# Two transformer layers on one core: the first GEMM of the MLP with high and low activation halves in one 512-column operand, and two sets of four PSUM banks

## The chip, the cores and the metric

The kernel runs on one core of a Trainium2 chip. The time is that of one execution on the device, in microseconds, as the median of several runs. The profile is of a single execution, recorded by the hardware.

## The reference

256 tokens of width 2048 pass through two different layers in fp32. The first layer is an RMS norm, a token mixing (sliding-window attention, gated linear attention and stick-breaking attention side by side), a residual, and then the MLP that the change is about. The second layer has windowed attention, a multi-scale pool and gated branches. What matters here:

```
def squared_relu_mlp(h, w1, w2):
    return jnp.square(jax.nn.relu(h @ w1)) @ w2
...
h = rmsnorm(x, norm_mlp[l])
x = x + squared_relu_mlp(h, w_mlp_in[l], w_mlp_out[l])
```

`w_mlp_in` is 2048 x 8192 and `w_mlp_out` 8192 x 2048.

## The kernel before

**Split operands.** Every GEMM operand, weight or activation, is split into a high part of a shorter float type (fp32r, written by a copy) and a low part (the value less its high part). A product is the sum of three matmuls: high by high, high by low, low by high. Activations lie transposed, as chunks of 128 features by 256 tokens: `x_hi`, `x_lo` (operand "X"), `y_hi`, `y_lo` ("Y"), and "M" for the last GEMM.

**Subs.** All weights come as subs of 256 rows by up to 512 columns (two chunks, `SUB`). SP loads a sub into one of 8 `raw` slots (L552), ScalarE copies it to `w_hi` (L975), VectorE subtracts for `w_lo` (L1213), and TensorE multiplies it; `w_hi` and `w_lo` have 4 slots. ScalarE and VectorE run 3 subs ahead of TensorE. TensorE waits for `lo_ready` before a sub and raises `used` after it.

**Two forms of GEMM.** In the straight form (L635) 128 tokens of the activation are the weights of the array and 512 columns of w move; the result has tokens on its partitions. In the turned form (L618) 128 columns of w are the array's weights and 256 tokens of an activation move; the result is transposed and can be the next GEMM's operand. There each sub has 2 chunks x 4 cuts x 3 matmuls of 256 columns, and two cuts share a PSUM bank.

**Phases.** P1 is the first layer's projections and mixing, P2 the MLP, P3 to P5 the second layer. P2 has four turns of 64 subs. A turn computes 2048 hidden columns: blocks 0 to 3 ("up0" to "up3") are the turned GEMM with operand Y, 8 subs each; blocks 4 to 7 ("down0" to "down3") are the straight GEMM with operand X and add to the residual. PSUM is two tensors of four banks: G (two halves of two banks), in which the GEMM blocks alternate, and S, for the transposes and small products of the stages. TensorE's code of P2 is unrolled; that of the others is a loop of four turns.

**Stages.** Other work is put at slots of the sub sequence by the list of `stage(...)` calls, with the number of semaphore steps on each engine. Each engine runs its stages in that order, after the sub of the slot plus its lead. After up block b, ScalarE writes Relu of G to `hid` (L1142), VectorE squares it in place (L1433), ScalarE copies it to `x_hi` (L1145) and VectorE subtracts for `x_lo` (L1437). After a down block, VectorE adds G, scaled, to the residual (L1460) and multiplies by the final gain (L1466), and ScalarE takes sums of squares (L1158), whose elementwise results are thrown away. During P2 VectorE also forms a matrix-vector product for the second layer (`ada_acc`, L1226) and stage `res_T` ahead of P2 transposes the residual into Y.

Of the kernel before, what the change touches and what calls it, by code (L numbers as in the profile page):

```python
# [119 lines left out]

IN2_TURNED = [2, 4, 4, 4, 4, 4, 4, 4, 4]
# [121 lines left out]
for _j in range(4):  # L243
    stage("P2", 8 * _j + 7, f"up{_j}", A=1, D=1)
    stage("P2", 8 * _j + 8, f"hid{_j}", A=1, D=1)
# [83 lines left out]
def done(e, name, turn=None):  # L329
    return step(e, name, BASE[name][2][e], turn)  # L330


def program(nc, t, out):
# [4 lines left out]
    with ctx:  # L338
# [19 lines left out]
        x_hi, at = put("X_hi", at, [P, KC, TOK], f32r)  # L358
        x_lo, at = put("X_lo", at, [P, KC, TOK], f32r)
# [12 lines left out]
        y_hi, _ = put("Y_hi", Y_AT, [P, KC, TOK], f32r)  # L372
        y_lo, _ = put("Y_lo", Y_AT + 16 * KB, [P, KC, TOK], f32r)
# [82 lines left out]
        OPER = {"X": (x_hi, x_lo), "Y": (y_hi, y_lo), "M": (m_hi, m_lo)}  # L456

# [70 lines left out]
        def chunked(tile):  # L528

            return tile[:, :, :].rearrange("p a (c q) -> p (a c) q", q=TOK)  # L530

# [71 lines left out]
        def _(pe):  # L603
# [3 lines left out]
            def gemm(s, loop, slot, row_, turned=0):  # L607
# [23 lines left out]
                for c in range(SUB):  # L631
                    for tt in range(NT):
                        tok = slice(P * tt, P * (tt + 1))
                        for k, (a, w) in enumerate(((hi, w_hi), (hi, w_lo), (lo, w_hi))):
                            ins = nc.tensor.matmul(G[:, bank, tt, 0:n], a[:, c0 + c, tok], w[:, s % SPLIT, c, 0:n],  # L635
                                                   start=first and c == 0 and k == 0,
                                                   stop=last and c == SUB - 1 and k == 2)
                ins.then_inc(used, 1)
# [36 lines left out]
            def loop_waits(phase, s, i):  # L675

                if phase == "P2":
                    b = s // 8
                    if s in (0, 5, 6):
                        pe.wait_ge(dve_side, i * TURN["P2"]["D"] + step("D", "up0", 0) - {0: 4, 5: 3, 6: 1}[s])  # L680
                    if s in (7, 8):
                        pe.wait_ge(dve_side, step("D", "up0", 0, i))
                    if b in (2, 3) and s % 8 == 0:
                        pe.wait_ge(act_side, done("A", f"up{b - 2}", i))
                    if b in (4, 5) and s % 8 == 0:
                        pe.wait_ge(act_side, done("A", f"up{b - 2}", i))
                    if b == 4 and s % 2 == 0:
                        pe.wait_ge(dve_side, done("D", f"hid{(s % 8) // 2}", i))
                    if b in (6, 7) and s % 8 == 0:
                        pe.wait_ge(dve_side, step("D", f"down{b - 6}", 2, i))  # L690
# [14 lines left out]
            def main(s, loop, slot, phase=None, i=None, local=None):  # L705
# [7 lines left out]
                elif phase == "P2":  # L713
                    loop_waits(phase, local, i)
                    b, p = local // 8, local % 8
                    gemm(s, loop, slot, ("Y" if b < 4 else "X", SUB * p, (b + 1) % 2, NW, p == 0, p == 7), 4 if b < 4 else 0)
# [9 lines left out]
            def turn_chunks(name, src, chunks, i=None, gain=None):  # L726
# [3 lines left out]
                for k in range(len(chunks) // 2):  # L730
# [7 lines left out]
                    for c in range(2):  # L738
                        f = src(chunks[2 * k + c])
                        for tt in range(NT):  # L740
                            ins = swap(S[:, k % 4, TOK * c + P * tt:TOK * c + P * (tt + 1)], f(tt))
# [960 lines left out]
```

## Time and profile before

| | us |
|---|---|
| median of 3 runs (lowest, highest) | 1726.42 (1726.27, 1726.49) |
| the profiled execution | 1727.31 |
| its span, first to last instruction | 1725.3 |
| PE busy | 1702.7 (99%) |
| DVE busy | 1058.1 (61%) |
| ACT busy | 827.2 (48%) |
| mean granted clock of PE | 0.998 |

Engines are PE (TensorE), DVE (VectorE), ACT (ScalarE), POOL (GpSimd) and SP, which issues transfers; PEld is PE's loading of array weights, which overlaps its matmuls. A granted clock of 1.00 is 2.4 GHz. Successive matmuls overlap in the records, so the length of one is not what it costs; the distance from one start to the next is. A busy share says nothing of who is waited for: that is read from the waits.

### The profile page before, as it was taken

How to read it: one execution, taken by the hardware profiler on the slowest of the kernel's cores; microseconds unless marked ns; L12 is line 12 of the kernel's file. 1: busy time of each engine (PE TensorE's matmuls, PEld its weight loads, DVE VectorE, ACT ScalarE, POOL GpSimd, SP SyncE). 2: the span in 40 equal slices, each digit the busy share in tenths (PEclk: the TensorE clock that was granted, in tenths of full speed). 3: DMA queues.
4: the chain of work that ended last, by engine and by line, in shares of the span. 5: the costliest groups of instructions: out<-in, count | busy, mean ns of one | idle time of the engine just before them, and what ended most of it. 6: DMA issues, size and time to landing. Idle time of an engine off the chain costs nothing. (4 is left out here: it accounts for less than half of the span.)

```text
span 1725.3 us, 29026 instructions
## 1 busy us (share of the span) xinstructions
PE 1702.7 (99%) x11193; PEld 1543.8 (89%) x11193; DVE 1058.1 (61%) x1105; ACT 827.2 (48%) x1075; POOL 20.0 (1%) x39
## 2 busy tenths in 40 slices
PE   9999999999999999999999999999999999999997
PEld 6888888789998999889988998799999999999986
DVE  4544546556777777777776777775565544545554
ACT  6445564545445544544455445444444545444442
POOL 1000000000000000000000000000000000000000
PEclk9999999999999999999999999999999999999999
DMA  8642545466777678777777777665546665565562
GB/s 302 192 147 69 192 147 157 137 209 232 278 268 268 228 273 277 261 253 252 271 256 256 280 253 250 220 210 171 172 147 184 195 185 186 184 185 185 175 202 75
DMA packets 170546, 361.61 MB, mean 210 GB/s; under 512 B 10891, under 2 KB 15307, under 8 KB 170192
## 3 DMA queue, kind: packets, MB, share of 16 engines
q1 hardware_dynamic: 168416, 352.63, 62.2%
q0 software_dynamic: 2032, 7.56, 1.3%
q8 instruction: 75, 1.23, 0.3%
q14 instruction: 23, 0.19, 0.0%
HBM read 358.00 MB, written 2.15 MB: 209 GB/s over the span
## 5 line engine op out<-in xcount | busy, mean ns | idle before, releaser
L1213 DVE TENSOR_TENSOR w_lo<-raw,w_hi 128x1024 fp32r<-128x1024 f32 (+2 forms) x576 | 689.3, 1209 | 516.7 <-ACT w_hi L975 514.9
L975 ACT ACTIVATE w_hi<-raw 128x1024 fp32r<-128x1024 f32 (+2 forms) x576 | 595.4, 1046 | 589.8 <-PE G L618 331.5
L618 PE MATMUL G<-Y_hi,w_hi 128*128 128x256 f32 x2080 | 584.6, 281 | 1.0 <-DVE Y_lo L1313 1.0
L618 PE MATMUL G<-Y_hi,w_lo 128*128 128x256 f32 x2080 | 580.7, 279 | 0.0
L618 PE MATMUL G<-Y_lo,w_hi 128*128 128x256 f32 x2080 | 579.9, 279 | 0.0
L618 PEld LDWEIGHTS G<-Y_hi,w_hi 128*128 128x128 f32 x2080 | 391.0, 188 | 2.5 <-DVE Y_lo L1313 1.2
L618 PEld LDWEIGHTS G<-Y_lo,w_hi 128*128 128x128 f32 x2080 | 391.1, 188 | 1.2 <-issue 1.0
L618 PEld LDWEIGHTS G<-Y_hi,w_lo 128*128 128x128 f32 x2080 | 390.9, 188 | 0.0
L635 PE MATMUL G<-w_hi,X_hi 128*128 128x512 f32 (+2 forms) x992 | 384.4, 388 | 0.0
L635 PE MATMUL G<-w_hi,X_lo 128*128 128x512 f32 (+2 forms) x992 | 379.8, 383 | 0.0
L635 PE MATMUL G<-w_lo,X_hi 128*128 128x512 f32 (+2 forms) x992 | 379.6, 383 | 0.0
L635 PEld LDWEIGHTS G<-w_hi,X_hi 128*128 128x128 f32 x992 | 186.4, 188 | 39.5 <-issue 3.8
L635 PEld LDWEIGHTS G<-w_hi,X_lo 128*128 128x128 f32 x992 | 186.3, 188 | 36.8
L635 PEld LDWEIGHTS G<-w_lo,X_hi 128*128 128x128 f32 x992 | 186.5, 188 | 35.8 <-issue 0.7
L1226 DVE SCALAR_TENSOR_TENSOR ada_acc<-ada_w,c_silu,ada_acc 128x768 f32<-128x768 f32 x120 | 121.3, 1011 | 0.0
L618 PE MATMUL G<-X_hi,w_hi 128*128 128x256 f32 x256 | 72.4, 283 | 0.0
L618 PE MATMUL G<-X_lo,w_hi 128*128 128x256 f32 x256 | 72.4, 283 | 0.0
L618 PE MATMUL G<-X_hi,w_lo 128*128 128x256 f32 x256 | 72.4, 283 | 0.0
L635 PE MATMUL G<-w_hi,M_hi 128*128 128x512 f32 x128 | 49.8, 389 | 0.0
L635 PE MATMUL G<-w_lo,M_hi 128*128 128x512 f32 x128 | 49.8, 389 | 0.0
L635 PE MATMUL G<-w_hi,M_lo 128*128 128x512 f32 x128 | 49.8, 389 | 0.0
L618 PEld LDWEIGHTS G<-X_hi,w_lo 128*128 128x128 f32 x256 | 49.1, 192 | 0.0
(271 smaller groups left out, 1015.2 us busy)
## 6 DMA issues: line engine op xcount, KB each, us to landing
raw<-in_w_in SPq DMA_DIRECT2D x144, 512.0 KB, 4.4
raw<-in_w_mlp_in SPq DMA_DIRECT2D x128, 512.0 KB, 5.4
raw<-in_w_mlp_out SPq DMA_DIRECT2D x128, 512.0 KB, 6.6
ada_w<-in_w_ada SPq DMA_DIRECT2D x64, 768.0 KB, 4.7
raw<-in_w_out SPq DMA_DIRECT2D x64, 512.0 KB, 4.2
raw<-in_w_merge SPq DMA_DIRECT2D x64, 512.0 KB, 4.3
raw<-in_w_branch_attn SPq DMA_DIRECT2D x16, 512.0 KB, 4.0
raw<-in_w_branch_pool SPq DMA_DIRECT2D x16, 512.0 KB, 4.3
```

Source lines behind the costliest of these rows:

```text
L618: ins = nc.tensor.matmul(G[:, bank, j // 2, TOK * (j % 2):TOK * (j % 2 + 1)], w[:, s % SPLIT, c, cut], a[:, c0 + c, :], start=first and c ...
L635: ins = nc.tensor.matmul(G[:, bank, tt, 0:n], a[:, c0 + c, tok], w[:, s % SPLIT, c, 0:n], start=first and c == 0 and k == 0, stop=last and ...
L975: nc.scalar.activation(w_hi[:, s % SPLIT, :, 0:n], raw[:, k, :, 0:n], ACT.Copy).then_inc(hi_ready, 1)
L1213: nc.vector.tensor_tensor(w_lo[:, s % SPLIT, :, 0:n], raw[:, k, :, 0:n], w_hi[:, s % SPLIT, :, 0:n], ALU.subtract).then_inc(lo_ready, 1)
L1226: nc.vector.scalar_tensor_tensor(a, w, cs[:, v:v + 1], a, ALU.mult, ALU.add).then_inc(ada_free, 1)
```

## The change

The high and low half of each activation chunk now lie next to each other (`X_pair`, `Y_pair`: chunk, half, token), so that 512 columns can move at once. In the up blocks `gemm_pair` takes the place of the turned form: for each chunk and cut one matmul moves both halves against `w_hi` into a whole bank, and one moves the high half against `w_lo` into the bank's left 256 columns. A block so needs four banks: up0 and up2 use S, up1 and up3 use G. Its eviction first copies the right halves to `right` (the memory of `x_nf`), then VectorE adds the left halves (first step), and then writes the larger of the sum and 0, times the sum, to `hid` (second step). The down blocks use the token banks 2, 3 (in S) and then 0, 1 (in G). ScalarE's discarded squares go to `hid` instead of S, the transposes of `res_T3` go to G instead of S, the product after the last down block to the other half of G, and TensorE's waits follow the new banks.

```diff
+O_BANK = [2, 3, 0, 1]
...
-    stage("P2", 8 * _j + 7, f"up{_j}", A=1, D=1)
+    stage("P2", 8 * _j + 7, f"up{_j}", A=1, D=2)
     stage("P2", 8 * _j + 8, f"hid{_j}", A=1, D=1)
...
-        x_hi, at = put("X_hi", at, [P, KC, TOK], f32r)
-        x_lo, at = put("X_lo", at, [P, KC, TOK], f32r)
+        x_pair, at = put("X_pair", at, [P, KC, 2, TOK], f32r)
+        x_hi, x_lo = x_pair[:, :, 0, :], x_pair[:, :, 1, :]
...
-        y_hi, _ = put("Y_hi", Y_AT, [P, KC, TOK], f32r)
-        y_lo, _ = put("Y_lo", Y_AT + 16 * KB, [P, KC, TOK], f32r)
+        y_pair, _ = put("Y_pair", Y_AT, [P, KC, 2, TOK], f32r)
+        y_hi, y_lo = y_pair[:, :, 0, :], y_pair[:, :, 1, :]
...
+        def token_bank(bank, tt):
+
+            return G[:, bank, tt, :] if bank < 2 else S[:, 2 * (bank - 2) + tt, :]
+
+        def turn_bank(name, k):
+
+            return G[:, 1, k, :] if name == "res_T3" else S[:, k % 4, :]
+
+        S_BANKS = [S[:, k, :] for k in range(4)]
+        G_BANKS = [G[:, k // 2, k % 2, :] for k in range(4)]
...
+        right = x_nf[:, :, :].rearrange("p a (c q) -> p (a c) q", q=TOK)
+
+        def halves_of(four, k):
+
+            banks = S[:, :, :] if four is S else G[:, :, :, :].rearrange("p a b q -> p (a b) q")
+            return banks[:, :, TOK * k:TOK * (k + 1)]
...
                         tok = slice(P * tt, P * (tt + 1))
                         for k, (a, w) in enumerate(((hi, w_hi), (hi, w_lo), (lo, w_hi))):
-                            ins = nc.tensor.matmul(G[:, bank, tt, 0:n], a[:, c0 + c, tok], w[:, s % SPLIT, c, 0:n],
+                            ins = nc.tensor.matmul(token_bank(bank, tt)[:, 0:n], a[:, c0 + c, tok], w[:, s % SPLIT, c, 0:n],
                                                    start=first and c == 0 and k == 0,
                                                    stop=last and c == SUB - 1 and k == 2)
+                ins.then_inc(used, 1)
...
+            def gemm_pair(s, loop, slot, lhs, c0, banks, first, last):
+
+                pe.wait_ge(lo_ready, count(s, loop, 1))
+                both = PAIR[lhs]
+                for c in range(SUB):
+                    for j, bank in enumerate(banks):
+                        cut = slice(P * j, P * (j + 1))
+                        nc.tensor.matmul(bank, w_hi[:, s % SPLIT, c, cut],
+                                         both[:, c0 + c, :, :].rearrange("p a q -> p (a q)"),
+                                         start=first and c == 0, stop=False, skip_group_check=True)
+                        ins = nc.tensor.matmul(bank[:, 0:TOK], w_lo[:, s % SPLIT, c, cut], both[:, c0 + c, 0, :],
+                                               start=False, stop=last and c == SUB - 1, skip_group_check=True)
                 ins.then_inc(used, 1)
...
                 if phase == "P2":
                     b = s // 8
-                    if s in (0, 5, 6):
-                        pe.wait_ge(dve_side, i * TURN["P2"]["D"] + step("D", "up0", 0) - {0: 4, 5: 3, 6: 1}[s])
-                    if s in (7, 8):
-                        pe.wait_ge(dve_side, step("D", "up0", 0, i))
-                    if b in (2, 3) and s % 8 == 0:
-                        pe.wait_ge(act_side, done("A", f"up{b - 2}", i))
-                    if b in (4, 5) and s % 8 == 0:
-                        pe.wait_ge(act_side, done("A", f"up{b - 2}", i))
+                    if s == 0:
+                        pe.wait_ge(dve_side, step("D", "down1", 2, i - 1) if i else done("D", "res_T2"))
+                    if i == 0 and s in (6, 7):
+                        pe.wait_ge(dve_side, step("D", "res_T3", s - 5))
+                    if s == 8:
+                        pe.wait_ge(dve_side, step("D", "down3", 2, i - 1) if i else done("D", "res_T3"))
+                    if s in (16, 24, 32, 48):
+                        pe.wait_ge(dve_side, step("D", f"up{0 if s == 16 else 1 if s == 24 else 2 if s == 32 else 3}", 1, i))
                     if b == 4 and s % 2 == 0:
                         pe.wait_ge(dve_side, done("D", f"hid{(s % 8) // 2}", i))
-                    if b in (6, 7) and s % 8 == 0:
-                        pe.wait_ge(dve_side, step("D", f"down{b - 6}", 2, i))
...
-                    gemm(s, loop, slot, ("Y" if b < 4 else "X", SUB * p, (b + 1) % 2, NW, p == 0, p == 7), 4 if b < 4 else 0)
+                    if b < 4:
+                        gemm_pair(s, loop, slot, "Y", SUB * p, (S_BANKS, G_BANKS)[b % 2], p == 0, p == 7)
+                    else:
+                        gemm(s, loop, slot, ("X", SUB * p, O_BANK[b - 4], NW, p == 0, p == 7))
...
-                            ins = swap(S[:, k % 4, TOK * c + P * tt:TOK * c + P * (tt + 1)], f(tt))
+                            ins = swap(turn_bank(name, k)[:, TOK * c + P * tt:TOK * c + P * (tt + 1)], f(tt))
...
-                    fold(G[:, 1, 0, 0:2 * KC], 0, 2 * KC)
+                    fold(G[:, 0, 0, 0:2 * KC], 0, 2 * KC)
 
                     for _ in range(WARM_UP[2]):
-                        nc.tensor.matmul(G[:, 1, 1, :], mats[:, C_ONES, :], norm_f[:, 0:NW], start=True, stop=True)
...
-                    nc.scalar.activation(hid[:, :, :], G[:, (b + 1) % 2, :, :], ACT.Relu).then_inc(act_side, 1)
+                    nc.scalar.activation(right[:, :, :], halves_of((S, G)[b % 2], 1), ACT.Copy).then_inc(act_side, 1)
                 elif name[:3] == "hid":
                     b = int(name[3:])
+                    act.wait_ge(dve_side, done("D", f"up{b}", i))
                     nc.scalar.activation(x_hi[:, 4 * b:4 * b + 4, :], chunked(hid), ACT.Copy).then_inc(act_side, 1)
...
-                        junk = S[:, 3, :] if k < 2 else src
+                        junk = hid[:, tt, :] if k < 2 else src
                         nc.scalar.activation(junk, src, ACT.Square, scale=D_MODEL ** -0.5,
...
                     dve.wait_ge(act_side, done("A", name, i))
-                    nc.vector.tensor_tensor(hid[:, :, :], hid[:, :, :], hid[:, :, :], ALU.mult).then_inc(dve_side, 1)
+                    nc.vector.tensor_tensor(right[:, :, :], halves_of((S, G)[int(name[2:]) % 2], 0), right[:, :, :],
+                                            ALU.add).then_inc(dve_side, 1)
+                    dve.wait_ge(dve_side, step("D", name, 1, i))
+                    nc.vector.scalar_tensor_tensor(chunked(hid), right[:, :, :], 0.0, right[:, :, :],
+                                                   ALU.max, ALU.mult).then_inc(dve_side, 1)
...
-                        nc.vector.scalar_tensor_tensor(x[:, tt, c], G[:, (n + 1) % 2, tt, :], stat[:, 44 + tt:45 + tt],
+                        nc.vector.scalar_tensor_tensor(x[:, tt, c], token_bank(O_BANK[n], tt), stat[:, 44 + tt:45 + tt],
                                                        x[:, tt, c], ALU.mult, ALU.add).then_inc(dve_side, 1)
```

TensorE where P2 begins, before. L605 transposes residual chunks; the rows after it are the first matmuls of up0, out<-operands and the shape that moves.

```order
L605 MATMUL S<-mats,x_res 128x128 x8
L618 MATMUL G<-Y_hi,w_hi 128x256
L618 MATMUL G<-Y_lo,w_hi 128x256
L618 MATMUL G<-Y_hi,w_lo 128x256
L618 MATMUL G<-Y_hi,w_hi 128x256
L618 MATMUL G<-Y_lo,w_hi 128x256
L618 MATMUL G<-Y_hi,w_lo 128x256
```

The same place in the changed kernel.

```order
L626 MATMUL G<-mats,x_res 128x128 x8
L668 MATMUL S<-Y_pair,w_hi 128x512
L671 MATMUL S<-Y_pair,w_lo 128x256
L668 MATMUL S<-Y_pair,w_hi 128x512
L671 MATMUL S<-Y_pair,w_lo 128x256
```

Three rows for a cut became two, and the outputs moved from G to S, those of the transposes from S to G.

VectorE where up0 ends, before. L1213 is the split of a sub, L1433 and L1437 are the block's stages, and the rows REGISTER_ALU, which compute semaphore values, are part of the loop.

```order
L1226 SCALAR_TENSOR_TENSOR ada_acc<-ada_w,c_silu,ada_acc 128x768
L483 ISA x2
L1432 REGISTER_ALU
L1433 TENSOR_TENSOR hid<-hid 128x1024
L1212 REGISTER_ALU
L1213 TENSOR_TENSOR w_lo<-raw,w_hi 128x1024
L483 REGISTER_ALU
L1436 REGISTER_ALU
L1437 TENSOR_TENSOR X_lo<-hid,X_hi 128x1024
L1212 REGISTER_ALU
L1213 TENSOR_TENSOR w_lo<-raw,w_hi 128x1024
```

The same place in the changed kernel; L1250 is the split of a sub.

```order
L1263 SCALAR_TENSOR_TENSOR ada_acc<-ada_w,c_silu,ada_acc 128x768
L497 ISA x2
L1469 REGISTER_ALU
L1470 TENSOR_TENSOR x_nf<-S,x_nf 128x1024
L1472 REGISTER_ALU
L1473 SCALAR_TENSOR_TENSOR hid<-x_nf 128x1024
L1249 REGISTER_ALU
L1250 TENSOR_TENSOR w_lo<-raw,w_hi 128x1024
L497 REGISTER_ALU
L1477 REGISTER_ALU
L1478 TENSOR_TENSOR X_pair<-hid,X_pair 128x4x256
```

Two instructions with a wait between them stand where the square stood, ahead of the split of the fourth sub of the next block; the rest keeps its place.

## Rows read from the trace of the kernel before

**Rows 1.** The page: span, and busy time, share and count of each engine
```profile
span 1725.3 us, 29026 instructions
PE 1702.7 (99%) x11193; PEld 1543.8 (89%) x11193; DVE 1058.1 (61%) x1105; ACT 827.2 (48%) x1075; POOL 20.0 (1%) x39
```

**Rows 2.** Waits of PE from 395 to 1125 us: total, times, longest
```profile
PE S L605 <- DVE y_n L1302: 2.0, 1, 2.0
PE S L605 <- DVE x_res L1430: 1.0, 1, 1.0
PE G L618 <- DVE Y_lo L1313: 1.0, 1, 1.0
```

**Rows 3.** PE by form, whole span: busy us, mean ns of one
```profile
L618 PE MATMUL G<-Y_hi,w_hi 128*128 128x256 f32 x2080 | 584.6, 281 | 1.0 <-DVE Y_lo L1313 1.0
L635 PE MATMUL G<-w_hi,X_hi 128*128 128x512 f32 x928 | 365.4, 394 | 0.0
```

**Rows 4.** Stretches of the MLP, turns 1 and 2; columns as in the fence
```profile
core 0: us, PE busy (x) PEld busy (x) DVE busy (x) ACT busy (x) POOL busy (x), PEclk, DMA share, GB/s
405.68:495.36 89.68, 89.68 (x771) 89.68 (x770) 63.31 (x60) 42.05 (x46) 0.00 (x0) 1.00 0.74 257
495.36:582.42 87.06, 87.06 (x386) 72.08 (x385) 64.91 (x65) 42.92 (x58) 0.00 (x0) 1.00 0.75 264
582.42:672.03 89.61, 89.61 (x770) 89.60 (x768) 64.25 (x60) 42.02 (x46) 0.00 (x0) 1.00 0.76 261
672.03:759.09 87.06, 87.06 (x386) 72.07 (x385) 64.92 (x65) 42.92 (x58) 0.00 (x0) 1.00 0.75 263
```

**Rows 5.** PE in the timeline: start us, length us, instruction; one stretch per kind
```profile
452.08 0.28 PE L618 MATMUL G<-Y_lo,w_hi 128*128 128x256 f32 x1
452.20 0.28 PE L618 MATMUL G<-Y_hi,w_lo 128*128 128x256 f32 x1
...
1401.98 0.28 PE L618 MATMUL G<-X_hi,w_hi 128*128 128x256 f32 x1
1402.10 0.28 PE L618 MATMUL G<-X_lo,w_hi 128*128 128x256 f32 x1
```

**Rows 6.** PE alone: P1 256-column block, then P4 operands X, Y
```profile
67.79:74.99 7.20, 7.20 (x63) 1.00 0.74 251
1399.11:1422.15 23.04, 23.04 (x195) 1.00 0.62 184
1422.15:1467.38 45.23, 45.23 (x387) 1.00 0.60 186
```

**Rows 7.** DVE and ACT in the timeline after an up block ends
```profile
451.82 1.23 DVE L1433 TENSOR_TENSOR hid<-hid 128x1024 f32<-128x1024 f32 x1 [1.54 <-ACT hid L1142]
452.97 1.22 DVE L1213 TENSOR_TENSOR w_lo<-raw,w_hi 128x1024 fp32r<-128x1024 f32 x1
454.10 1.01 DVE L1226 SCALAR_TENSOR_TENSOR ada_acc<-ada_w,c_silu,ada_acc 128x768 f32<-128x768 f32 x1
455.03 1.22 DVE L1437 TENSOR_TENSOR X_lo<-hid,X_hi 128x1024 fp32r<-128x1024 f32 x1
456.17 1.22 DVE L1213 TENSOR_TENSOR w_lo<-raw,w_hi 128x1024 fp32r<-128x1024 f32 x1
...
450.76 1.03 ACT L1142 ACTIVATE hid<-G 128x1024 f32<-128x1024 f32 x1 [1.74 <-PE G L618]
```

**Rows 8.** DVE by form, whole span
```profile
L1556 DVE TENSOR_TENSOR sig<-G,sig 128x1024 f32<-128x1024 f32 x4 | 4.9, 1224 | 2.7 <-PE G L618 2.7
L1358 DVE SCALAR_TENSOR_TENSOR soft<-probs,soft 128x1536 f32<-128x1536 f32 x2 | 3.5, 1750 | 0.0
```

**Rows 9.** ACT by form, 405 to 1115 us
```profile
L1158 ACT ACTIVATE S<-x_res 128x512 f32<-128x512 f32 x32 | 19.3, 603 | 43.9 <-DVE x_res L1460 43.4
L1158 ACT ACTIVATE x_nf<-x_nf 128x512 f32<-128x512 f32 x31 | 19.0, 615 | 0.0
```

**Rows 10.** Waits of ACT and of the load queue, 405 to 1113 us
```profile
ACT w_hi L975 <- PE G L618: 154.3, 92, 1.7
ACT w_hi L975 <- PE G L635: 135.0, 84, 1.7
...
SPq L552 <- DVE w_lo L1213: 228.6, 128, 7.8
```

More of the change, by code:

```diff
@@ L456, in program @@
         OPER = {"X": (x_hi, x_lo), "Y": (y_hi, y_lo), "M": (m_hi, m_lo)}
+        PAIR = {"X": x_pair, "Y": y_pair}
+        def token_bank(bank, tt):
[4 more added lines that the diff above has]
+        G_BANKS = [G[:, k // 2, k % 2, :] for k in range(4)]
         raw_in = [sem(f"raw_in{k}") for k in range(RAW)]
@@ L780, in stages @@
                     pe.wait_ge(dve_side, step("D", "down2", 2, QUARTERS - 1))
-                    fold(G[:, 1, 0, 0:2 * KC], 0, 2 * KC)
+                    fold(G[:, 0, 0, 0:2 * KC], 0, 2 * KC)
                     for _ in range(WARM_UP[2]):
-                        nc.tensor.matmul(G[:, 1, 1, :], mats[:, C_ONES, :], norm_f[:, 0:NW], start=True, stop=True)
+                        nc.tensor.matmul(G[:, 0, 1, :], mats[:, C_ONES, :], norm_f[:, 0:NW], start=True, stop=True)
                     return
@@ L986, in halves @@
                         act.wait_ge(used, OUT_AT - len(ALL) + c // SUB + 1)
-                    src = S[:, k % 4, :].rearrange("p (c q) -> p c q", c=2)
+                    src = turn_bank(name, k).rearrange("p (c q) -> p c q", c=2)
                     if gain is None:
@@ L1235, in halves @@
                     c = chunks[2 * k]
-                    src = S[:, k % 4, :].rearrange("p (c q) -> p c q", c=2)
+                    src = turn_bank(name, k).rearrange("p (c q) -> p c q", c=2)
                     if gain is None:
@@ L1290, in stages @@
                     dve.wait_ge(pe_side, done("P", name))
-                    nc.vector.tensor_copy(ada_v[:, 0, :], G[:, 1, 0, 0:KC])
-                    nc.vector.scalar_tensor_tensor(ada_v[:, 1, :], G[:, 1, 0, KC:2 * KC], 1.0, pre_g[:, :],
+                    nc.vector.tensor_copy(ada_v[:, 0, :], G[:, 0, 0, 0:KC])
+                    nc.vector.scalar_tensor_tensor(ada_v[:, 1, :], G[:, 0, 0, KC:2 * KC], 1.0, pre_g[:, :],
                                                    ALU.add, ALU.mult).then_inc(dve_side, 1)
```

## The prediction

> **What bounds the kernel now.** I read the page first. PE is busy for 1702.7 of 1725.3 us, DVE for 61% and ACT for 48% [rows 1], so the first question is whether anything but TensorE's own pace counts. The waits of PE answer it for the part that the change touches: from 395 to 1125 us there are three, 4.0 us together, and all lie where a phase begins; none is inside the four turns of the MLP [rows 2]. A busy PE is not PE at its peak, however, and the mean of one matmul (281 and 394 ns [rows 3]) overlaps the next one, so it can't be used as a price. The price is the step from start to start, which I take from stretches that begin and end with a run of one kind. The first GEMM of a turn ("up", L618) issues 4 blocks x 8 subs x 24 = 768 matmuls that move 256 columns, and takes 89.61 us from its first start to that of the next GEMM: 116.7 ns each. The second GEMM ("down", L635) issues 384 that move 512 columns, in 87.06 us: 226.7 ns each [rows 4]. (The count in brackets has up to three more, which were in flight at the edge.) The granted clock is 1.00 there, the 2.4 GHz level, so 256 columns stream in 106.7 ns and 512 in 213.3, by division. What is left is a surcharge of 10.0 ns per matmul in the up GEMM and 13.3 in the down GEMM. Both GEMMs move 768 x 256 columns per turn; the up GEMM is dearer by 2.55 us only because it cuts them into twice as many instructions. That surcharge is what bounds the gain.
>
> **What the surcharge depends on.** Two more stretches separate length from operand. In P1 one block moves 256 columns of w: 60 matmuls in 7.20 us, 120.0 ns. In P4 the X operand moves in 256 columns: 192 in 23.04 us, 120.0 ns. The Y operand in the same phase: 384 in 45.23 us, 117.8 ns [rows 6]; single starts show the same pace, 0.12 us apart [rows 5]. So w moving pays 13.3 at 256 columns and 13.3 at 512: the surcharge is one per matmul and does not grow with the length. And Y moving pays less than w or X: 10.0 in P2, 11.1 in P4. Why Y is cheaper the rows don't say.
>
> **The change part by part.** Moved columns. Per chunk and 128 weight columns three matmuls of 256 columns become one of 512 (both halves of Y against w_hi) and one of 256 (the high half against w_lo): the same 768 columns, one instruction fewer. Per turn that is 4 blocks x 8 subs x 2 chunks x 4 cuts = 256 triples, in four turns 1024 matmuls and 1024 weight loads fewer. A triple costs 3 x 116.7 = 350.0 ns. The new 256-column one keeps its own row, 116.7 ns. For the 512-column one no row exists with Y moving. Bounds: with Y's surcharge 213.3 + 10.0 = 223.3; the row of the same length is 226.7. I take 223.3, since the length showed no part in the surcharge and the operand did. The pair is then 340.0 ns, 10.0 less, and 1024 x 10.0 = 10.2 us. At the dear end both members pay 13.3 (346.7, 3.3 less, 3.4 us in all). At the cheap end, the weight load of the 256-column matmul has a 512-column stream to hide behind, and its surcharge vanishes: 223.3 + 106.7 = 330.0, 20.5 us. The 226.7 row has just that much time for its load and pays 13.3 all the same, so that end is far off.
>
> The Trainium skill, "TensorE: Matmul & The Clock Gate", section "Back-to-back issue gap", gives a warm matmul its columns over 2.4 GHz and a fixed 2.5 ns. By that rule 1024 instructions fewer would be an estimated 2.6 us. This trace has a fixed part too, but of 10.0 to 13.3 ns [rows 4, 6], so the sum goes by the rows.
>
> Eviction of an up block. Before: ACT 1.03 us (Relu out of PSUM), DVE 1.23 (square), ACT hid to X_hi, DVE 1.22 (X_lo) [rows 7]. After: the same ACT instruction as a copy of the right halves, DVE adds the left halves out of PSUM, then DVE does max and multiply in one, then as before. The add has the shape of the gate product out of PSUM, 1.22 us; the second takes the square's place, at 1750 x 1024/1536 = 1167 ns by the nearest row up to 1.23 [rows 8]. So DVE gains one instruction of 1.22 us per block, 16 in all, 19.6 us of busy time. Its load in an up stretch rises from 64.25 of 89.61 us [rows 4] to 69.1 of an expected 87.0, 80%. It costs nothing as long as w_lo stays ahead of PE. At the block end near 450.5 (405.68 plus two blocks of 22.4) subs 0 to 2 of the next block are already split. w_lo of sub 3 ends at 452.97 + 1.22 = 454.2 and PE wants it three subs of 2.80 us later, at 458.9. Now it ends at 455.4 and is wanted at 458.7 (subs of 2.72): 3.3 us to spare. w_lo of sub 4 ends at 457.4, now at 458.6, wanted at 461.4: 2.8 us to spare, the smallest margin. Then the lag is worked off, since DVE needs 1.22 to 2.2 us per sub of 2.72. I add nothing.
>
> Waits of PE. Block 0 of a turn now writes S, whose last reader is the DVE of down1, and block 1 writes G, last read for down3: both ended long before (down1 two blocks earlier, down3 during block 0). Blocks 2 and 3 wait for the add of blocks 0 and 1, a whole block of 21.8 us after it. The waits of s = 5 to 8 shrink to those of the first turn. The two places where PE does wait, 1.0 us ahead of the MLP and 2.0 + 1.0 after it [rows 2], keep their chains; res_T3 turns into G instead of S. Nothing either way.
>
> Scratch of ACT. In the down blocks the discarded squares go to hid in SBUF instead of S: 603 against 615 ns [rows 9], 12 ns twice per block, beside 87 us of PE work except after the last block: 0.02 us.
>
> Transfers. ACT waits for PE and for no transfer, and the load queue waits for w_lo (free slots), 228.6 us in all [rows 10]. Consumption rises by 3% in the up stretches from 261 GB/s [rows 4], with a down stretch already at 264 GB/s and no wait. Nothing.
>
> Down GEMM. X_hi and X_lo are interleaved too; its matmuls keep their form. 0, though an address could matter as little or as much as Y against X did: 3.3 ns x 1536 is 5.1 us either way, which I hold unlikely since each slice stays contiguous and as aligned as before.
>
> Sum: the profiled execution took 1727.31 us for a span of 1725.3. Span 1725.3 - 10.2 = 1715.1, that execution 1717.1; the median of the runs shown, 1726.42, lies 0.89 lower, so **1716.2 us**.
>
> **Rivals.**
> A. The 512-column matmul pays what every 512-column row pays, 226.7. Pair 343.4, 6.6 ns less, 6.8 us in all: 1719.6. For it: all rows of that length agree. Against: its neighbours' moving operand is w.
> B. The surcharge goes with the address pattern, and the new order of two writes per bank loses Y's advantage: 346.7, 3.4 us, 1723.0. For it: Y paid 11.1 in P4, so its 10.0 isn't fixed.
> C. The change gives no time because the third matmul was hidden anyway: pair 350, 1726.4. Against: the down GEMM runs the same columns in 2.55 us less per turn.
> D. Slower: DVE's second instruction makes w_lo of sub 4 late after every up block. It decides from 2.8 us of lag beyond my sum, for instance if the add out of four strided PSUM banks took 4.0 us instead of 1.2. Each further us costs 16; at 3.8 us of lag PE loses 16 - 10.2 = 6 us net: 1732. Against: all 128x1024 DVE rows are at 1.22 to 1.23, out of PSUM or not [rows 7, 8].
> E. More than forecast, towards the cheap end: 1710.
>
> **How the numbers follow.** Forecast 0.47 (with values between it and A, such as 11.1 each: 342.2, 8.0 us), A 0.25, B 0.11, C 0.04, D 0.07, E 0.06. What can be told from no change is 0.2%, 3.5 us: B falls just inside it, at 3.4, so most of B and C are "same". Faster: 0.47 + 0.25 + 0.06 and a third of B, 0.82; same 0.11; slower 0.07. The range reaches from 3 us beyond the forecast, 1713.2, over A to B with a little behind it, 1723.4; outside are C, D and most of E, 0.17.
>
> **What would show it.** The up stretch of turns 2 to 4 from first start to the next GEMM's: 512 matmuls in 87.0 us (forecast), 87.9 (A), 88.8 (B), 89.6 (C); down stretches unchanged at 87.06; starts alternately 0.22 and 0.12 us apart; no wait of PE on w_lo between 405 and 1113; DVE busy some 5 us more per up stretch, its two new rows near 1.2 us; ACT's square into hid at 0.61. The forecast is wrong if the down stretch moves, if P3 or P4 (Y and X moving, line otherwise untouched) change pace through the new layout, or if PE shows waits on DVE inside the MLP.

## The result and the profile after

The changed kernel takes 1724.05 us (median of 20 runs) against 1727.03 for the kernel before on the same chips: a ratio of 0.9983, 95% interval 0.9977 to 0.9989. That is 3.0 us, less than 0.2%: small, but the interval excludes no change. It is under a third of the 10.2 us that were forecast, and 1724.05 lies just outside the range, whose dear end was 1723.4. The profiled execution's span fell from 1725.3 to 1721.9 us. Two more comparisons gave 0.9986 (0.9977 to 0.9995) and 0.9982 (0.9973 to 0.9991).

The stretches of the MLP show where the 3.4 us of span come from. The columns are those of [rows 4], whose rows these answer; turns 1 and 2 of the changed kernel:

```profile
405.31:494.15 88.84, 88.84 (x516) 78.76 (x514) 66.64 (x63) 41.71 (x46) 0.00 (x0) 1.00 0.75 256
494.15:581.20 87.05, 87.05 (x386) 72.07 (x385) 65.94 (x66) 42.80 (x58) 0.00 (x0) 1.00 0.76 264
581.20:669.97 88.77, 88.77 (x514) 78.67 (x512) 67.59 (x63) 41.68 (x46) 0.00 (x0) 1.00 0.77 265
669.97:757.02 87.05, 87.05 (x386) 72.07 (x385) 65.95 (x66) 42.79 (x58) 0.00 (x0) 1.00 0.74 263
1395.33:1418.37 23.04, 23.04 (x195) 23.04 (x194) 10.94 (x9) 9.92 (x12) 0.00 (x0) 1.00 0.61 186
1418.37:1463.60 45.23, 45.23 (x387) 45.23 (x385) 22.91 (x19) 21.71 (x23) 0.00 (x0) 1.00 0.58 185
```

An up stretch went from 89.61 to 88.77 us, 0.84 us per turn and 3.4 in four turns; the down stretches (87.05) and P4's X and Y stretches [rows 6] are what they were. 88.77 us over 256 pairs is 346.8 ns for a long and a short matmul, where three short ones had cost 350.0 and 340.0 was forecast. The starts, from the timeline of TensorE in the changed kernel:

```profile
581.56 0.40 PE L668 MATMUL S<-Y_pair,w_hi 128*128 128x512 f32 x1
581.79 0.28 PE L671 MATMUL S<-Y_pair,w_lo 128*128 128x256 f32 x1
581.91 0.40 PE L668 MATMUL S<-Y_pair,w_hi 128*128 128x512 f32 x1
582.14 0.28 PE L671 MATMUL S<-Y_pair,w_lo 128*128 128x256 f32 x1
```

After a long matmul the next start is 0.23 us away, after a short one 0.12, and a pair repeats every 0.35. None of it is waiting. TensorE's waits from 395 to 1125 us are the three of [rows 2], with the same lengths:

```profile
PE S L626 <- DVE y_n L1339: 2.0, 1, 2.0
PE G L626 <- DVE x_res L1467: 1.0, 1, 1.0
PE G L639 <- DVE Y_pair L1350: 1.0, 1, 1.0
```

VectorE after the same block end as in [rows 7] (timeline of the changed kernel):

```profile
451.03 1.23 DVE L1470 TENSOR_TENSOR x_nf<-G,x_nf 128x1024 f32<-128x1024 f32 x1 [1.51 <-ACT x_nf L1178]
452.29 1.23 DVE L1473 SCALAR_TENSOR_TENSOR hid<-x_nf 128x1024 f32<-128x1024 f32 x1
453.44 1.22 DVE L1250 TENSOR_TENSOR w_lo<-raw,w_hi 128x1024 fp32r<-128x1024 f32 x1
454.57 1.01 DVE L1263 SCALAR_TENSOR_TENSOR ada_acc<-ada_w,c_silu,ada_acc 128x768 f32<-128x768 f32 x1
455.50 1.22 DVE L1478 TENSOR_TENSOR X_pair<-hid,X_pair 128x1024 fp32r<-128x1024 f32 x1
456.64 1.22 DVE L1250 TENSOR_TENSOR w_lo<-raw,w_hi 128x1024 fp32r<-128x1024 f32 x1
```

Both new instructions take 1.23 us, and the split of the fifth sub ends at 457.9, with TensorE's need at some 461. The engines around TensorE kept out of its way, as expected, and the whole question is what a matmul costs.

### The profile page after: what moved, and what is told of

It reads as the page before. It is cut to its first block and busy times, and to the rows that moved or that the text cites. A ratio compares the mean times of both kernels' runs of the same rounds, so it can differ in the third digit from the quotient of the medians.

```text
span 1721.9 us, 26992 instructions
## 1 busy us (share of the span) xinstructions
PE 1697.4 (99%) x10169; PEld 1498.5 (87%) x10169; DVE 1075.4 (62%) x1121; ACT 825.3 (48%) x1075; POOL 20.0 (1%) x39
## 5 line engine op out<-in xcount | busy, mean ns | idle before, releaser
L1250 DVE TENSOR_TENSOR w_lo<-raw,w_hi 128x1024 fp32r<-128x1024 f32 (+2 forms) x576 | 688.6, 1208 | 495.9 <-ACT w_hi L1011 494.8
L656 PE MATMUL G<-w_hi,X_pair 128*128 128x512 f32 (+2 forms) x1472 | 449.9, 384 | 2.0 <-DVE w_lo L1250 1.5
L639 PE MATMUL G<-Y_pair,w_hi 128*128 128x256 f32 x2112 | 376.7, 281 | 1.0 <-DVE Y_pair L1350 1.0
L639 PEld LDWEIGHTS G<-Y_pair,w_hi 128*128 128x128 f32 x2112 | 322.9, 188 | 3.4 <-issue 1.9
L656 PEld LDWEIGHTS G<-w_hi,X_pair 128*128 128x128 f32 x1472 | 272.7, 188 | 59.3 <-issue 5.8
L639 PE MATMUL G<-Y_pair,w_lo 128*128 128x256 f32 x1056 | 295.3, 280 | 0.0
L656 PE MATMUL G<-w_lo,X_pair 128*128 128x512 f32 (+2 forms) x736 | 280.0, 380 | 0.0
L639 PEld LDWEIGHTS G<-Y_pair,w_lo 128*128 128x128 f32 x1056 | 198.4, 188 | 0.0
L668 PE MATMUL S<-Y_pair,w_hi 128*128 128x512 f32 x512 | 178.0, 390 | 0.0
L668 PE MATMUL G<-Y_pair,w_hi 128*128 128x512 f32 x512 | 177.8, 390 | 0.0
L656 PE MATMUL S<-w_hi,X_pair 128*128 128x512 f32 x512 | 158.3, 389 | 0.0
L671 PE MATMUL G<-Y_pair,w_lo 128*128 128x256 f32 x512 | 144.4, 282 | 0.0
L668 PEld LDWEIGHTS G<-Y_pair,w_hi 128*128 128x128 f32 x512 | 96.1, 188 | 20.1
L671 PEld LDWEIGHTS G<-Y_pair,w_lo 128*128 128x128 f32 x512 | 96.8, 189 | 0.0
```

Source lines behind the costliest of these rows:

```text
L639: ins = nc.tensor.matmul(G[:, bank, j // 2, TOK * (j % 2):TOK * (j % 2 + 1)], w[:, s % SPLIT, c, cut], a[:, c0 + c, :], start=first and c ...
L656: ins = nc.tensor.matmul(token_bank(bank, tt)[:, 0:n], a[:, c0 + c, tok], w[:, s % SPLIT, c, 0:n], start=first and c == 0 and k == 0, stop ...
L668: nc.tensor.matmul(bank, w_hi[:, s % SPLIT, c, cut], both[:, c0 + c, :, :].rearrange("p a q -> p (a q)"), start=first and c == 0, stop=Fal ...
L671: ins = nc.tensor.matmul(bank[:, 0:TOK], w_lo[:, s % SPLIT, c, cut], both[:, c0 + c, 0, :], start=False, stop=last and c == SUB - 1, skip_ ...
L1250: nc.vector.tensor_tensor(w_lo[:, s % SPLIT, :, 0:n], raw[:, k, :, 0:n], w_hi[:, s % SPLIT, :, 0:n], ALU.subtract).then_inc(lo_ready, 1)
```

## The experiments

Of eighteen runs sixteen are edits of the changed kernel or of the one before, and two (e11, e16) are the changed kernel repeated. "Long" is a matmul that moves 512 columns, "short" one of 256. Most verdicts rest on one number of a profile, the length of a stretch from its first start to the next stretch's. For the up and down stretches of turns 2 to 4 it repeats to 0.1 us within a run and between the three profiles of the changed kernel; the stretches of P3 and P4 do not always (see under e15 to e17). Whole times of single runs are named only where they add something. The diffs are abridged to what was edited.

**1. Is it the banks? Three short matmuls in the new banks.**

```diff
-  matmul(bank, w_hi[cut], both[c, both halves])
+  matmul(bank[:, 0:256],   w_hi[cut], both[c, high])
+  matmul(bank[:, 256:512], w_hi[cut], both[c, low])
   matmul(bank[:, 0:256],   w_lo[cut], both[c, high])
```

> The changed kernel with one edit: in the up blocks the 512-column matmul is cut into two of 256 columns (high half into the bank's left, low half into its right), so the three short matmuls of the kernel before are back, in the new banks and the new layout. Theory 'length' (a short matmul that moves Y pays 10.0 ns beside short ones, and loses that beside a long one): 768 matmuls per turn at 116.7 ns, the up stretch takes 89.6 us again. Theory 'banks' (a new bank with every cut, or another half of it, costs the 3.3 ns): 120.0 ns each, 92.2 us.

TensorE in the second up stretch (us, PE busy and count, clock, transfers):

```profile
583.58:673.18 89.60, 89.60 (x769) 1.00 0.75 260
```

89.60 us: new banks, new layout and new eviction leave a short matmul at 116.7 ns. The price lies in the long one and its mix with the short.

**2. What does a long matmul cost when Y moves? All long.**

```diff
-  matmul(bank[:, 0:256], w_lo[cut], both[c, high])
+  matmul(bank, w_lo[cut], both[c, both halves])
```

> The changed kernel with one edit: the matmul against w_lo moves both halves too (512 columns; the product low by low is added to what is computed), so all matmuls of the up blocks are long. Theory 'every long matmul pays 13.3': 512 per turn at 226.7 ns, 116.1 us per up stretch. Theory 'the long one pays 10 and the short one beside it 16.7': 223.3 ns, 114.3 us.

```profile
611.62:731.09 119.47, 119.47 (x514) 1.00 0.59 202
```

233.3 ns each. Neither theory had that: the long matmul pays not 10.0 and not 13.3 but 20.0 ns above its 213.3. With Y moving, the surcharge doubled with the length.

**3. Does a short one get its price back among its like? Long ones first.**

```diff
-  for c: for cut: long(c, cut); short(c, cut)
+  for c: for cut: long(c, cut)
+  for c: for cut: short(c, cut)
```

> The changed kernel with one edit: within a sub all eight 512-column matmuls come first, then all eight of 256 columns. Theory 'length' (the neighbour decides): the short ones, now among themselves, are back at 116.7 and a pair costs 343.3, 87.9 us per up stretch against 88.77 in the changed kernel. Theory 'weights' (what makes short ones cheap is that two in a row have the same array weights or come from both halves of Y): 346.7, 88.8 us as in the changed kernel.

```profile
583.60:673.42 89.82, 89.82 (x514) 1.00 0.76 262
```

350.9 ns for a long and a short, close to the sum of the unmixed 233.3 and 116.7. Both theories missed. Alternating the two is worth 4 ns per pair; why it is worth anything no run shows.

**4. Is it the address? Y 32 bytes lower, in the kernel before.**

```diff
-  Y_AT = (room - 64 - 32 * KB) // 32 * 32
+  Y_AT = (room - 64 - 32 * KB) // 32 * 32 - 32
```

> The kernel before with one edit: Y lies 32 bytes lower in SBUF (the start address has the remainder 0 by 64, as X and w have, where it had 32). Theory 'address' (Y moves cheaper than X because of where it starts): the up stretch goes from 116.7 to 120.0 ns per matmul, 92.2 us against 89.6, and the whole run is some 10 us longer in the MLP. Theories 'length', 'banks' and 'weights': no change, 89.6 us.

```profile
584.56:676.71 92.15, 92.15 (x769) 1.00 0.72 254
...
1437.56:1483.64 46.08, 46.08 (x386) 1.00 0.57 182
```

92.15 us where 89.60 had been, and Y in P4 at 120.0 ns (46.08 us) instead of 117.8. The whole run took 1745.29 us against 1727.36 for the kernel before beside it: 18 us for a shift of 32 bytes. Y had been cheaper than w and X because it started at another place, not because it was Y.

**5 to 8. Whose address counts, and how?** In the changed kernel: Y alone lower by 32, everything but Y higher by 32, X (and the tiles behind it) higher by 32 with w in place, Y lower by 16.

```diff
e5  Y_AT = (...) // 32 * 32 - 32
e6  raw, at = put("raw", 32, ...)
e7  x_pair, at = put("X_pair", at + 32, ...)
e8  Y_AT = (...) // 32 * 32 - 32, and Y starts 16 bytes into its tile
```

> The changed kernel with one edit: Y lies 32 bytes lower, so that its start address has the remainder 0 by 64, as X and w have. Theory 'address, two tariffs' (by the runs so far: remainder 32 costs 10.0 ns per 256 moved columns, so 10.0 and 20.0; remainder 0 costs 13.3 per matmul at either length): the steps are 226.7 and 120.0, the pair stays at 346.7 and the up stretch at 88.8 us, while P3 and P4 get slower (Y at 120.0, 46.08 us per 384 in P4 against 45.23). Theory 'the long one always pays 20 with Y moving': 233.3 and 120.0, 90.5 us.

> The changed kernel with one edit: all tiles of the lower part (raw, w_hi, w_lo, the residual, X and all behind) start 32 bytes higher, Y stays. w, X and Y now all have the remainder 32 by 64. Theory 'own address': w moving in 512 columns goes from 226.7 to 233.3 ns in the down stretches (89.6 us against 87.06), P1 and P5, and X moving in 256 columns goes from 120.0 to 116.7 in P4 (22.4 us against 23.03). Theory 'difference to the array weights' address' (operands with the same remainder as the weights pay 13.3): w and X keep 226.7 and 120.0, and Y, which now agrees with w, goes to 120.0 in P3 and P4.

> The changed kernel with one edit: X and all small tiles behind it start 32 bytes higher; w stays at the remainder 0 by 64. Theory 'own address of what moves': P4's X stretches take 22.4 us in place of 23.03 (4 of them: 2.5 us), the down stretches, in which X is the array's weights and w moves, stay at 87.06, and the run is some 2.5 us shorter than the changed kernel. Theory 'either operand': the down stretches get longer, up to 89.6 us.

> The changed kernel with one edit: Y starts 16 bytes lower, with the remainder 16 by 64. Theory 'off or on' (any start that is no multiple of 64 splits the reads the same way): as with the remainder 32, 233 and 117 ns for the long and the short matmul, 88.8 us, P4's Y stretches 45.2 us. Theory 'by degree' (the remainder 32 is special): other steps, from 226.7 up to 240 for the long one.

TensorE of e5, second up and down stretch:

```profile
583.52:673.96 90.44, 90.44 (x514) 1.00 0.75 258
673.96:761.02 87.06, 87.06 (x386) 1.00 0.74 263
```

Of e6, the first up stretch, then the same two as of e5, and an X stretch of P4:

```profile
405.28:494.11 88.83, 88.83 (x515) 1.00 0.74 256
581.18:671.62 90.44, 90.44 (x514) 1.00 0.75 260
671.62:758.68 87.06, 87.06 (x386) 1.00 0.75 261
1406.59:1429.63 23.04, 23.04 (x194) 1.00 0.60 182
```

Of e7, the same three:

```profile
589.34:678.10 88.76, 88.76 (x513) 1.00 0.76 261
678.10:767.70 89.60, 89.60 (x387) 1.00 0.73 257
1411.37:1433.77 22.40, 22.40 (x195) 1.00 0.60 187
```

Of e8, the second up stretch and a Y stretch of P4:

```profile
581.30:670.06 88.76, 88.76 (x514) 1.00 0.76 265
1418.52:1464.10 45.58, 45.58 (x387) 1.00 0.55 184
```

e6 puts w and X at another remainder, and nothing of theirs changes: down 87.06, X in P4 23.04. What changes is Y, which agrees with them now: the up stretches of turns 2 to 4 go to 90.44, as in e5, where Y was moved to them. So the price does not follow an operand's own address but how the address of what moves stands to that of the array's weights. e7 completes it: X alone off by 32 makes the short matmuls in which it moves cheaper (116.7 instead of 120.0) and the long ones in which it is the array's weights dearer (233.3 instead of 226.7). In e8 the pair stayed at 346.7 ns but as 225.0 and 121.7 from start to start, and P4's short Y matmuls went to 118.7 ns: neither theory of e8 has both.

One stretch does not obey. In turn 1 of e6 the up stretch took 88.83 us, with the same instructions and the same addresses as the later ones at 90.44 (in e5 it took 90.5 like the others). Addresses alone do not fix the price; what the engine did before has a part in it, and that shows again in P3 and P4 below.

e5's pair costs 353.3 ns. The theory of two tariffs (346.7) missed, while 'the long one always pays 20 with Y moving' had just this sum, 233.3 + 120.0. Whether its long matmul is right is for the next run to say.

**9. A long matmul with Y moving where the addresses agree.** The edits of 2 and of e5 together.

> Two edits to the changed kernel: the matmul against w_lo moves both halves (all 512 columns, as in the run of that kind before), and Y lies 32 bytes lower, so that Y and w have the same remainder by 64. Theory 'remainders of the two operands' (a run of long matmuls costs 226.7 ns each where they agree and 233.3 where they differ, whichever operand moves): 226.7 ns, 116.1 us per up stretch against 119.47 with Y at the other remainder. Theory 'Y moving in 512 columns costs more, wherever it lies': 233 ns or more, 119.5 us.

```profile
609.74:725.79 116.05, 116.05 (x514) 1.00 0.62 208
```

226.7 ns, as the rule of remainders had it and as in every long row of the trace before. So 'the long one always pays 20 with Y moving' falls, though it had e5's sum: the unmixed prices are 226.7 and 120.0 where the addresses agree, and their alternating mix costs 353.3, which is 6.7 more than its parts.

**10. How much does VectorE's second instruction have to spare?**

```diff
-  scalar_tensor_tensor(hid, right, 0.0, right, max, mult)
+  the same, four times, each waiting for the one before it
```

> The changed kernel with the last VectorE instruction of each up block's eviction (max and multiply, some 1.2 us) done four times instead of once, 3.7 us more per block. Theory 'margin of 2.8 us' (as the prediction worked it out): TensorE now waits for w_lo of the fourth or fifth sub after each up block, some 0.9 us each, 16 times, 14 us in all. Theory 'VectorE is not on the path at all': no wait, the time of the changed kernel. Theory 'the changed kernel's second VectorE instruction already costs': some 3.7 us per block, 59 us.

VectorE's four instructions after a block end, TensorE's waits in this kernel, 405 to 1113 us, and its second turn:

```profile
452.72 5.01 DVE L1476 SCALAR_TENSOR_TENSOR hid<-x_nf 128x1024 f32<-128x1024 f32 x4
...
PE S L656 <- DVE w_lo L1250: 2.6, 8, 0.4
PE G L668 <- DVE w_lo L1250: 1.9, 8, 0.2
PE S L668 <- DVE w_lo L1250: 0.9, 4, 0.2
...
584.30:675.02 90.72, 89.86 (x514) 1.00 0.72 249
675.02:763.30 88.28, 87.63 (x386) 1.00 0.76 271
```

The turn is 3.2 us longer, 0.8 per block (14 us in all were expected, 12.7 measured). The four instructions took 5.01 us, 3.8 more than the one, so 3.0 us per block cost nothing, near the margin of 2.8 us that was worked out; the one instruction that the change adds costs nothing. The waits came as twenty short ones, 5.4 us together, and not as sixteen of 0.9: since successive matmuls overlap in the records, the idle time shown is less than the distance that the starts lose.

**11, 12, 15 to 17. Putting the rule to use.** In P4 X moves (short matmuls), in P1 and P2 X is the array's weights (long): one and the same place cannot serve both. e12 gives P4 an operand 32 bytes higher over the same memory; e15 and e17 also move what lies behind, M among it, by 64 and by 128 bytes in all instead of 32. e11 and e16 are the changed kernel again.

```diff
+  z_pair, at = put("Z_pair", X_AT + 32, [P, KC, 2, TOK], f32r)   # P4's operand
+  at += 32       # e15 only; 96 in e17
```

> The changed kernel, timed on the same chip beside the kernel before and the next one: about 3 us faster than before (0.9983), up stretch 88.77 us, P4's X stretch 23.03 and its Y stretch 45.23 us.

> The changed kernel with one edit: in P4, where X moves in 256 columns, the operand lies 32 bytes higher than in P1 and P2, where it is the array's weights and w moves in 512. Theory 'remainders of the two operands' (short alone: 116.7 where they differ, 120.0 where they agree; long alone: 226.7 where they agree): the down stretches stay at 87.06 us, the four X stretches of P4 take 22.4 us instead of 23.03, 2.5 us less in all, and perhaps 1.7 us more where Y's stretches go from 45.23 to 44.8. So 2.5 to 4.2 us faster than the changed kernel, 5.5 to 7.2 faster than before. Theory 'chance of the whole arrangement': P4 unchanged.

> The kernel with P4's X operand 32 bytes higher, and all tiles behind it 64 bytes higher than in the changed kernel instead of 32, so that M (the array's weights in P5, w moves in 512 columns) has w's remainder again. In the run without this, P5's 384 matmuls took 233.3 ns instead of 226.7. Theory 'remainders': P5 is back at 226.7, 2.5 us less; P4 keeps its 4.2 us; together some 4.2 us faster than the changed kernel and 7 faster than before, ratio 0.996. Theory 'the loss in P5 has another cause': 1722.9 as it was.

> The changed kernel once more, beside the kernel before and the arrangement with P4's X and all behind it moved: 3 us faster than before; about 4.2 us slower than that arrangement by theory 'remainders', 1.8 us by the theory that P5's loss has another cause.

> The kernel with P4's X operand 32 bytes higher, and all tiles behind it 128 bytes higher than in the changed kernel (M's start address has the remainder 0 by 128, as w's). Theory 'remainders by 128': P5 is back at 226.7 ns per matmul, 87.0 us for its 384, P4 keeps 116.7 ns; some 2.5 us faster than with 64 bytes, 4.2 us faster than the changed kernel, 1719.7 us, ratio to before 0.9957. Theory 'any move of M costs': P5 stays at 233.4, 1722.2.

| kernel | us (median) | ratio to before, interval |
|---|---|---|
| e11, changed kernel | 1724.73 | 0.9986 (0.9977 to 0.9995) |
| e12, P4's X +32 | 1722.90 | 0.9973 (0.9963 to 0.9982) |
| e16, changed kernel | 1724.69 | 0.9982 (0.9973 to 0.9991) |
| e15, and the rest +64 | 1722.20 | 0.9972 (0.9962 to 0.9982) |
| e17, and the rest +128 | 1722.41 | 0.9971 (0.9960 to 0.9983) |

P4 of e12, its X and Y stretch, and P5:

```profile
1395.06:1417.46 22.40, 22.40 (x195) 1.00 0.59 186
1417.46:1462.26 44.80, 44.80 (x387) 1.00 0.57 188
1619.06:1708.42 89.36, 89.36 (x385) 1.00 0.39 130
```

The same of e17, and ahead of them the 936 short Y matmuls from the end of P3 into P4:

```profile
1285.62:1396.05 110.43, 110.43 (x938) 1.00 0.57 182
1396.05:1418.66 22.61, 22.61 (x194) 1.00 0.61 187
1418.66:1463.89 45.23, 45.23 (x386) 1.00 0.55 186
1622.19:1711.55 89.36, 89.36 (x386) 1.00 0.38 130
```

In e12 P4 gave 3.8 us (four X stretches of 0.63 and three Y stretches of 0.43), and P5 took 2.5 back: its 384 long matmuls, with M as the array's weights, went from 226.7 to 233.3 ns. The net came to 1.8 us in the medians, where 2.5 to 4.2 were expected. In e15 and e17 P5 was expected back at 226.7, and stayed at 233.3, with M 64 and 128 bytes off: both missed, and the rule of remainders with them. The medians are about 2 us under the changed kernel and 5 under the one before, though the intervals of these and of the changed kernel overlap.

e17 shows one thing more. Its profiled execution took 1725.48 us, the longest of seven (median 1722.41), and in it the short matmuls of P3 and P4, X and Y alike, went at 117.8 ns. In the profiles of e12 and e15, with X and Y at the same places, they went at 116.7 (109.39, 22.40 and 44.80 us): 3.2 us less in all. In the changed kernel, e16's profile has 110.43 us for the same 936 where the two others have 109.39. So there are two paces for the same instructions at the same addresses, and the one that a stretch has holds for hundreds of matmuls. And Y's pace in P4 depends on the stretches beside it: it fell from 117.8 to 116.7 in e12 although neither Y nor w had moved.

**13, 14, 18. How regular is the rule?** e13: grouped order with agreeing addresses. e14: X higher by 16 bytes, what lies behind it by 64. e18: Y lower by 96 bytes, so that it stands 64 bytes off w by a period of 128.

> The changed kernel with two edits: within a sub all long matmuls come before all short ones, and Y has the same remainder by 64 as w (0). Theory 'like neighbours pay the unmixed price' (226.7 and 120.0): 346.7 per pair, 88.8 us per up stretch, against 353.3 and 90.44 in the alternating order with the same remainders. Theory 'a mix costs more in any order': 90 us or more.

> The changed kernel with one edit: X starts 16 bytes higher (remainder 16), all behind it 64 higher, so that only X changes its remainder. Theory 'only equal or unequal counts': the down stretches go to 233.3 ns, 89.6 us, as with X 32 bytes higher, and P4's X to 116.7. Theory 'by degree' (Y at 16 had steps of 225.0 and 121.7 in the pair, and 118.7 for short ones in P4): the down stretches lie between 86.4 and 89.6 us, P4's X at some 118.7.

> The changed kernel with one edit: Y lies 96 bytes lower, so that its start has w's remainder by 64 but not by 128. Theory 'remainders by 128': as where they differ, the pair 346.7 ns (88.8 us per up stretch), P4's Y stretches at 44.8 to 45.6 us. Theory 'remainders by 64' for matmuls in which Y moves: the pair 353.3 (90.4 us), P4's Y 46.08 us.

The up stretch of e13; a down stretch and P4's X of e14; of e18 the up stretch, 80 us of the short Y matmuls at the end of P3, and P4's Y:

```profile
582.07:671.43 89.36, 89.36 (x514) 1.00 0.76 262
```

```profile
678.13:767.72 89.59, 89.59 (x387) 1.00 0.73 258
1411.16:1433.56 22.40, 22.40 (x194) 1.00 0.62 192
```

```profile
584.53:674.98 90.45, 90.45 (x514) 1.00 0.75 259
1295.00:1375.00 80.00, 80.00 (x681) 1.00 0.57 182
1426.68:1470.22 43.54, 43.54 (x386) 1.00 0.57 191
```

e13 costs 349.1 ns per pair, between the two theories. In e14, 16 bytes act on X as 32 did. e18 answers neither theory cleanly: the pair is at 353.3, as where the addresses agree, while P4's short Y matmuls fell to 113.4 ns, the cheapest of all. Yet at the end of P3 the same matmuls of Y against w took 117.8 ns (some 679 in 80 us), and dropped to 113.4 only after the first X stretch. So neither 64 nor 128 is simply the period, and here too the pace depends on what ran before.

## Why the prediction missed, step by step

The step that failed is the price of the long matmul in "Moved columns". It took Y's surcharge of 10.0 ns over from the short matmul, since w paid 13.3 at both lengths and "the length showed no part in the surcharge and the operand did". Both halves of that were read from rows that never varied one thing alone: w and Y differed in their place, and w's constant surcharge holds only where the addresses agree. Alone, the long matmul with Y moving costs 233.3 ns (e2), a surcharge of 20.0 and not 10.0; beside short ones the pair costs 346.7 and not 340.0. The unmixed prices, measured:

| moving against weights | short | long |
|---|---|---|
| agree (Y of e4 and e9, X, w) | 120.0 | 226.7 |
| 32 bytes apart (Y of before, Y of e2, X of e7) | 116.7 | 233.3 |

Where they agree the surcharge is 13.3 per matmul, whatever its length; 32 bytes apart it is 10.0 per 256 columns. (Y of before also has rows at 117.8, in P4, which is the other pace of e17. The prediction met this as "Y paid 11.1 in P4".) In the second case, which is Y's, cutting out an instruction saves nothing by itself: 3 x 116.7 = 350.0 and 233.3 + 116.7 = 350.0. What the change gained is only what alternating long and short ones saves, 3.3 ns per pair, 1024 times, 3.4 us. The forecast's 10.0 was three times that. That the measured time falls outside the range and not just inside its dear end, where the same 346.7 stood, is a matter of 0.65 us, about as much as the level of the kernel before was off: the range was counted from three runs with a median of 1726.42, and twenty gave 1727.03.

Rival B named 346.7 and 3.4 us, and an address pattern as the cause, so its total was right, in part by luck. Its composition was not: it had 226.7 and 120.0, the profile shows 228.3 and 118.3 (the mean steps of an up stretch), and Y had not lost its advantage, as e1 shows. Rival A fell with e2 and e9: the long rows all agreed because all their operands did. Rival C was nearer than its 0.04 said: in the grouped order of e3 it holds to 1 ns.

The Trainium skill, "TensorE: Matmul & The Clock Gate", section "Back-to-back issue gap", made it 2.6 us, nearer than the forecast. The section gives the 2.5 ns for the isolated gap of a matmul, while each one here has a weight load of its own. The traces don't bear out a fixed 2.5 ns for this stream: surcharges here are 6.7 (e18, short) to 20.0 ns, so its total was near by coincidence.

The other steps held in what they meant for the time. VectorE: 1.23 us for the add as priced, 1.23 for the second where 1.17 to 1.23 was given; no wait, and a margin of 3.0 us by e10 where 2.8 was worked out. Its load in an up stretch rose by 3.3 us, to 67.6 and not to 69.1, and by 1.0 in the down stretch, where the last block's eviction falls. ScalarE's discarded squares into `hid` took 633 ns, not the 615 of the row used, and nothing noticed. The new PSUM banks and waits of TensorE cost nothing. Down stretches, P3 and P4 did not move with the interleaved layout, as forecast, apart from the other pace in e16: it left the addresses by 128 as they were. The warning in "Down GEMM", that an address could matter as much as Y against X did, was the right thought in the wrong place: it stood beside the sum and should have been a bound of the long matmul's price.

What stays open. By what mechanism the distance of the two addresses acts, and with which period: 16 and 32 bytes act alike on X but not on Y, and 64 fits neither class. What the engine carries from one stretch into the next: the traces show that it does (e6's first up stretch, the two paces of P3 and P4, e18's Y at 117.8 and then 113.4), not what it is. Why P5 stayed at 233.3 with M moved by 64 and by 128 bytes: M was moved in the same runs as P4's X was set off, and in all five kernels with P5 at 233.3 (e7, e12, e14, e15, e17) the short X matmuls of P4, just ahead, ran at 116.7 or 117.8 and not at 120.0. Whether M's own place or the state in which P4 leaves the engine decides was not separated. Untried too is the kernel before with Y lower by 96 bytes: if e18's 113.4 ns held in the MLP, its three short matmuls would cost 340.2, less than any pair here. That is an estimate, and e18's own 117.8 ns in P3 speaks against counting on it.

## What to carry to other kernels

When two kinds of matmul differ by a few ns per instruction in a trace, find out first what differs besides the property that you want to price: here operand, role, length and place all changed together, and place decided most of it. In a kernel bound by TensorE's steps, the start addresses of the operands are a parameter to look at: 32 bytes in the wrong direction cost 18 us here, six times what the change gave, though the best placing tried gained only some 2 us. And what merging matmuls saves can't be counted by the surcharge of one instruction. Measured, three short ones against the alternating pair, it was 3.3 ns with the operands 32 bytes apart (350.0 and 346.7, surcharge 10.0) and 6.7 where they agree (360.0 in e4 and 353.3 in e5, surcharge 13.3). So measure the new mix itself, in the place where it will run.

## What was unexpected of the hardware

- The step of a matmul depends on where the moving operand stands to the array's weights in SBUF: short 120.0 or 116.7 ns, long 226.7 or 233.3, for the same instructions at a granted clock of 1.00 (before, e2, e4, e7, e9; e6 shows that it is the relative place). 64 bytes off by 128, short ones took 113.4 ns in P4 and 117.8 at the end of P3 (e18).
- The same matmuls at the same addresses have more than one pace, and it can last for hundreds of them: 116.7 or 117.8 ns (e15 and e17; 109.39 or 110.43 us for 936 in profiles of the changed kernel), 88.83 us for the first up stretch of e6 and 90.44 for the others.
- Steps of a mix are not the sum of the unmixed ones. A pair 32 bytes apart costs 346.7 ns (parts 350.0), where the addresses agree 353.3 (parts 346.7), at 16 bytes (e8) 346.7 with starts 225.0 and 121.7 ns apart.
- The order matters as well: all long ones first costs 350.9 instead of 346.7 in the first case, and 349.1 instead of 353.3 in the second.
